# A hybrid decoder layer: the woven attention and recurrence stage with a step of its own for each part of a piece

## The edit

Inside a piece each part now has a constant of its own: the number of steps after 10n at which an engine does it. `turn(t, off)` gives the piece whose part with offset `off` is due at step t, `own_turn` the same for odd pieces only. Parts that stood behind one another in a step now stand several steps apart, and a piece extends over up to 23 steps (the mask at 22 and 23, the query rotation at 11, its transpose at 16, the gate at 18). Three things move between banks: v goes from `bX` to `bT`, and the query transpose, the gate and the mask go from `bT` to `bG`, behind the last read of gr. The eviction of the transposed keys goes from ScalarE (two ACTIVATEs, whose accumulator gave the block sums) to VectorE (one 128x512 operation and one 128x2), and the block sums come from four extra matmuls with one column. Of the 96 casts, the norm phase had 4, the woven stage 68, merge 10 and routing 14; now norm has none, the woven stage 71 (7 of them in the steps behind the last piece, each behind a wait for that step's scores), merge 8 and routing 17.

```diff
--- before.py
+++ after.py
@@ -405,8 +405,6 @@
                     if g >= 2:
                         e.wait_ge(*P.at("modrow", g - 2))
                     e.dma_start(out=wA[g % 2], in_=adw[:, :, 2 * D + g * 256:2 * D + (g + 1) * 256]).then_inc(*wa_in[g % 2].tick(g))
-                    if g % 4 == 3:
-                        cast_weights(e, g // 4)
 
             return pe, act, dve, pool, sp
 
@@ -441,10 +439,18 @@
             assert AR.off <= off_high
             AR.pop()
             bS = [pb[0], pb[1]]; bO = [pb[2], pb[3]]; bK, bT, bX, bG = pb[4], pb[5], pbtF[0], pbtF[1]
-            bTb = bT[:, :].bitcast(BF16)
+            bTb, bGb = bT[:, :].bitcast(BF16), bG[:, :].bitcast(BF16)
             N = 64
             SPAN = 80
             END = 9 * SPAN + 4
+
+            PX, PMB, PK, PQT, PV, PG, PR, PGATE, PI, PQ, PKT = 0, 22, 1, 16, 4, 5, 4, 18, 8, 6, 8
+            AER, AEG, AKSQ, AKR, AQR, AGS, AER2, AQSQ, ARR, AAA, AGE, AEG2 = 5, 8, 2, 4, 9, 5, 6, 6, 8, 9, 10, 11
+            AM, AG2, AW, AG3 = 11, 12, 13, 13
+            DKT, DMBT, DQN, DX, DW, DKSS, DV, DK, DGX, DQF, DH, DG1 = 9, 23, 10, 1, 12, 3, 4, 5, 14, 17, 15, 7
+            DGATE, DQSS = 19, 9
+            Y = 17
+            GQR, GXC, GU, GC_, GQT, GKR, GG, GT = 11, 3, 15, 4, 19, 6, 6, 9
 
             def chunks(g):
                 c0 = 8 * g + 4
...
                 return (hd, g - 1) if g else (hd - 1, 3)
 
+            def turn(t, off):
+                n, r = divmod(t - off, 10)
+                return n if r == 0 and 0 <= n < N else None
+
+            def own_turn(t, off):
+                n = turn(t, off)
+                return n if n is not None and n % 2 == 1 else None
+
             def piece(n):
                 return n // 8, n % 8
...
                     e.dma_start(out=dst, in_=src).then_inc(*small_in.tick("all"))
                 for t in range(END):
-                    n, d = t // 10, t % 10
-                    if d == 7 and own(n - 1):
-                        c, j = piece(n - 1)
-                        i = (n - 1) // 2
-                        e.wait_ge(*V.at("y", n - 1))
-                        e.dma_start(out=y_d[c * 128:(c + 1) * 128, own_cols(n - 1)], in_=yrb[i % 2]).then_inc(*yr_out[i % 2].tick(i))
+                    n = own_turn(t, Y + 1)
...
-                                e.wait_ge(*A.at("eg", n - 1))
-                            channels("x", n, bX, wx[c % 2])
+                    n = turn(t, PX)
+                    if n is not None:
+                        c, j = piece(n)
+                        if j == 0:
+                            e.wait_ge(*wrnn_in[c % 2].at(c))
+                        if n:
+                            e.wait_ge(*A.at("eg", n - 1))
+                        channels("x", n, bX, wx[c % 2])
+                    n = own_turn(t, PMB)
+                    if n is not None:
+                        e.wait_ge(*V.at("mball", n))
+                        for qt in range(4):
+                            m = e.transpose(bGb[0:16, qt * 128:(qt + 1) * 128], mball[:, qt, :], ident_bf)
+                        m.then_inc(*P.tick("mbT", n))
...
                         e.wait_ge(*V.at("yn", hd, g))
-                        if fill(n - 1):
-                            e.wait_ge(*A.at("kT", n - 1))
-                        if own(n - 2):
-                            e.wait_ge(*V.at("mbT", n - 2))
+                        if t < 8 * SPAN + 2:
+                            e.wait_ge(*V.at("kT", (t - PKT) // 10))
                         if hd or g:
                             e.wait_ge(*A.at("yT", *y_before(hd, g)))
                         for qt in range(4):
                             m = e.transpose(bTb[:, qt * 128:(qt + 1) * 128], yn[:, qt, :], ident_bf)
...
+                        c, j = piece(n)
                         if j == 0:
                             e.wait_ge(*wkvq_in[c % 2].at(c))
-                        if own(n - 1):
-                            e.wait_ge(*V.at("qn", n - 1))
-                        elif n:
-                            e.wait_ge(*V.at("k96", n - 1))
+                        if n:
+                            e.wait_ge(*V.at("qn" if own(n - 1) else "k96", n - 1))
                         project("k", n, bK, wk[c % 2])
...
-                                m = e.transpose(bT[:, qt * 128:(qt + 1) * 128], qn[:, qt, :], ident_f)
-                            m.then_inc(*P.tick("qT", n - 1))
-                        if fill(n):
-                            e.wait_ge(*V.at("xb", n))
-                            project("v", n, bX, wv[c % 2])
-                    if d == 4 and own(n):
+                    n = own_turn(t, PQT)
+                    if n is not None:
+                        e.wait_ge(*G.at("qrot", n))
+                        e.wait_ge(*V.at("gzx", n))
+                        for qt in range(4):
+                            m = e.transpose(bG[:, qt * 128:(qt + 1) * 128], qn[:, qt, :], ident_f)
+                        m.then_inc(*P.tick("qT", n))
+                    n = turn(t, PV)
+                    if n is not None:
+                        c, j = piece(n)
+                        if n:
+                            e.wait_ge(*V.at("kT", n - 1))
+                        for y in range(4):
...
+                    n = own_turn(t, PQ)
+                    if n is not None:
+                        e.wait_ge(*V.at("k96", n))
+                        project("q", n, bK, wq[n // 8 % 2])
+                    n = turn(t, PKT)
+                    if n is not None:
                         e.wait_ge(*G.at("krot", n))
                         e.wait_ge(*V.at("k96", n))
-                        if own(n - 1):
-                            e.wait_ge(*V.at("gb", n - 1))
-                        if own(n - 2):
-                            e.wait_ge(*V.at("mbT", n - 2))
-                        if y_turn(t - 7) is not None:
-                            e.wait_ge(*A.at("yT", *y_turn(t - 7)))
+                        e.wait_ge(*V.at("v", n))
                         for qt in range(4):
-                            m = e.transpose(bTb[:, qt * 128:(qt + 1) * 128], kbf[:, qt, :], ident_bf)
+                            e.transpose(bTb[:, qt * 128:(qt + 1) * 128], kbf[:, qt, :], ident_bf)
+                        for qt in range(4):
+                            m = e.matmul(bT[:, 256 + qt // 2:257 + qt // 2], lhsT=kbf[:, qt, :], rhs=ones_bf[:, 0:1],
...
+                    n = own_turn(t, AQR)
+                    if n is not None:
+                        e.wait_ge(*V.at("qss", n))
+                        e.activation(out=lnv2, in_=ssq2, func=AF.Ln, scale=1.0 / 128, bias=EPS).then_inc(*A.tick("qln", n))
+                        e.wait_ge(*A.at("qln", n))
+                        if n >= 3:
+                            e.wait_ge(*V.at("qn", n - 2))
+                        e.activation(out=rstd2, in_=lnv2, func=AF.Exp, scale=-0.5).then_inc(*A.tick("qrs", n))
+                    n = own_turn(t, AGS)
...
-                        if fill(n):
-                            e.wait_ge(*A.at("eg", n))
-                            e.activation(out=eg, in_=eg, func=AF.Ln, bias=1.0).then_inc(*A.tick("eg2", n))
-                            e.wait_ge(*P.at("kT", n))
-                            if j == 0:
-                                if c >= 1:
-                                    e.wait_ge(*P.at("gate", n - 1))
-                                if c >= 2:
-                                    e.wait_ge(*P.at("s", step_of(c - 2, 3, 31)))
-                            for b in range(2):
-                                m = e.activation(out=kT[c % 2][:, j * 512 + b * 256:j * 512 + (b + 1) * 256], in_=bTb[:, b * 256:(b + 1) * 256],
-                                                 func=AF.Copy, scale=kgc[:, 0:1], accum_out=kmT[:, 2 * j + b:2 * j + b + 1])
-                            m.then_inc(*A.tick("kT", n))
-                        if own(n):
...
+                    n = turn(t, DKT)
+                    if n is not None:
+                        c, j = piece(n)
+                        e.wait_ge(*P.at("kT", n))
+                        if j == 0:
+                            if c >= 1:
+                                e.wait_ge(*P.at("gate", n - 1))
+                            if c >= 2:
+                                e.wait_ge(*P.at("s", step_of(c - 2, 3, 31)))
+                        e.tensor_scalar(out=kT[c % 2][:, j * 512:(j + 1) * 512], in0=bTb[:, 0:512], scalar1=kgc[:, 0:1], scalar2=None, op0=ALU.mult)
+                        e.tensor_scalar(out=kmT[:, 2 * j:2 * j + 2], in0=bT[:, 256:258], scalar1=kgc[:, 0:1], scalar2=None,
+                                        op0=ALU.mult).then_inc(*V.tick("kT", n))
+                    n = own_turn(t, DMBT)
...
+                    n = own_turn(t, DGX)
+                    if n is not None:
+                        e.wait_ge(*A.at("gz3", n))
```

(128 more changed lines are left out.)

386 lines of the change are left out of this document (149 added, 237 removed).

## The program it belongs to

```python
def recurrent_branch(xr, gr, conv_w, conv_b, w_rg_a, b_rg_a, w_rg_x, b_rg_x, lru_lambda):
    B, S, _ = xr.shape
    xp = jnp.pad(xr, ((0, 0), (CONV_W - 1, 0), (0, 0)))
    xc = conv_b + conv_w[0] * xp[:, CONV_W - 1:CONV_W - 1 + S]
    for i in range(1, CONV_W):
        xc = xc + conv_w[i] * xp[:, CONV_W - 1 - i:CONV_W - 1 - i + S]
    xb = xc.reshape(B, S, RNN_BLOCKS, RNN_BW)
    r = jax.nn.sigmoid(jnp.einsum('bsnw,nwv->bsnv', xb, w_rg_a).reshape(B, S, D_RNN) + b_rg_a)
    ig = jax.nn.sigmoid(jnp.einsum('bsnw,nwv->bsnv', xb, w_rg_x).reshape(B, S, D_RNN) + b_rg_x)
    log_a = -LRU_C * r.astype(jnp.float32) * jax.nn.softplus(-lru_lambda.astype(jnp.float32))
    a = jnp.exp(log_a)
    mult = jnp.sqrt(-jnp.expm1(2.0 * log_a))
    mult = mult.at[:, 0].set(1.0)
    u = mult * (ig * xc).astype(jnp.float32)
    _, h = lax.associative_scan(_lin_combine, (a, u), axis=1)
    return h.astype(xr.dtype) * jax.nn.gelu(gr)


def moba_attention(q, k, v):  
    ...
    k_mean = jnp.mean(kp.astype(jnp.float32), axis=3)
    gate = jnp.einsum('bhsd,bhnd->bhsn', q.astype(jnp.float32), k_mean)
    gate = jnp.where(past, gate, -jnp.inf)
    _, sel = lax.top_k(gate, topk)
    ...
        p = jax.nn.softmax(jnp.concatenate([s_own, s_sel], axis=-1), axis=-1).astype(v.dtype)
    ...


def reference(x, c, positions, ada_w, ada_b, norm1_g, norm2_g, w_in, conv_w, conv_b,
              w_rg_a, b_rg_a, w_rg_x, b_rg_x, lru_lambda, q_norm_g, k_norm_g, b_gate,
              w_branch, w_out, w_router, b_router, w_up, b_up, w_down, b_down):
    B, S, D = x.shape
    split_at = [D_RNN, 2 * D_RNN, 2 * D_RNN + D_ATT, 2 * D_RNN + 2 * D_ATT, 2 * D_RNN + 3 * D_ATT]
    for l in range(DEPTH):
        mod = jax.nn.silu(c) @ ada_w[l] + ada_b[l]
        sh1, sc1, g1, sh2, sc2, g2 = jnp.split(mod[:, None, :], 6, axis=-1)
        h = rms_norm(x, norm1_g[l]) * (1.0 + sc1) + sh1
        proj = h @ w_in[l]
        xr, gr, q, k, v, gl = jnp.split(proj, split_at, axis=-1)
        y_rnn = recurrent_branch(xr, gr, conv_w[l], conv_b[l], w_rg_a[l], b_rg_a[l],
                                 w_rg_x[l], b_rg_x[l], lru_lambda[l])
        q = partial_rope(rms_norm(q.reshape(B, S, N_HEADS, HEAD_DIM), q_norm_g[l]), positions)
        k = partial_rope(rms_norm(k.reshape(B, S, N_HEADS, HEAD_DIM), k_norm_g[l]), positions)
        v = v.reshape(B, S, N_HEADS, HEAD_DIM)
        y_att = moba_attention(q.transpose(0, 2, 1, 3), k.transpose(0, 2, 1, 3),
                               v.transpose(0, 2, 1, 3))
        branches = jnp.stack([y_rnn, y_att], axis=2)
        z = jnp.einsum('bsgi,gid->bsgd', branches, w_branch[l])
        gates = jax.nn.sigmoid(gl.reshape(B, S, N_BRANCH, D_MODEL) + b_gate[l])
        mixed = jnp.sum(gates * z, axis=2) @ w_out[l]
        x = x + g1 * mixed
        h2 = rms_norm(x, norm2_g[l]) * (1.0 + sc2) + sh2
        x = x + g2 * moe_ffn(h2, w_router[l], b_router[l], w_up[l], b_up[l], w_down[l], b_down[l])
    return x

```

## Baseline

| what | value |
|---|---|
| time, median of 3 runs | 4125.37 us (4006.08 to 4243.84) |
| the profiled execution: its own time, its span | 4023.44 us, 4021.9 us |
| cores in that execution | 3978.2 to 4021.9 us, granted clock 0.851 to 0.854 |
| PE busy over the span | 3006.2 us (75%) |
| DVE, ACT, POOL busy | 1546.4, 1337.9, 1265.1 us (38%, 33%, 31%) |
| PE share of the chain that ended last | 63% |
| DMA | 605.43 MB, 151 GB/s mean |

### Its profile

The page is one execution under the profiler, slowest core; times in us unless marked ns, Lnnn a source line. Parts: engine busy times, 40 slices in busy tenths (PEclk is TensorE's granted clock), DMA queues, the critical chain, the costliest instruction groups (busy, mean ns, idle before and its releaser), DMA issues.

```text
span 4021.9 us, 58998 instructions; the slowest of 8 cores (3978.2 to 4021.9 us)
## 1 busy us (share of the span) xinstructions
PE 3006.2 (75%) x19295; PEld 1675.3 (42%) x19631; DVE 1546.4 (38%) x2940; ACT 1337.9 (33%) x2599; POOL 1265.1 (31%) x1387
## 2 busy tenths in 40 slices
PE   5444677788878788787568344444999999999997
PEld 5333444455555445453233122221444444444443
DVE  1223644444445444440122133332443444444443
ACT  0342555555555555564111011110222222222221
POOL 0002544343434343340100023333334343333332
PEclk9776888888888888886788666656999999999999
DMA  5768999665747474457995677727888997576676
GB/s 147 175 183 121 113 114 113 110 99 101 115 95 109 101 110 90 97 104 91 132 113 116 119 148 158 158 85 244 222 274 220 281 272 235 127 219 160 175 216 160
DMA packets 164375, 605.43 MB, mean 151 GB/s; under 512 B 75728, under 2 KB 109136, under 8 KB 149296
## 3 DMA queue, kind: packets, MB, share of 16 engines
q0 software_dynamic: 129968, 544.83, 66.8%
q1 hardware_dynamic: 29728, 44.22, 3.6%
q10 hardware_dynamic: 4384, 12.58, 1.0%
HBM read 1133.92 MB, written 288.10 MB: 354 GB/s over the span
## 4 chain that ended last, share of the span: by engine, by line
PE 63%; DMA 10%; issue 7%; DVE 7%; ACT 5%; POOL 5%; another core or an unknown queue 2%; SPq 0%; DVEq 0%; ACTq 0%; POOLq 0%
PE pg L1529 8%; PE pl L1540 8%; PE py L1514 8%; PE pbt L577 6%; PE py L571 5%; DMA arena<-x_seq 4%; PE pg L541 3%; PE pl L563 3%; DMA arena<-wupb_scr,widx_sb 3%; PE pbt L571 2%; PE pg L538 2%; PE pg L1143 2%; DVE arena L833 2%; PE pg L231 1%
## 5 line engine op out<-in xcount | busy, mean ns | idle before, releaser
L679 ACT ACTIVATE arena<-pg 128x512 bf16<-128x512 f32 (+3 forms) x640 | 360.8, 564 | 599.5 <-PE pg L541 544.0
L1529 PE MATMUL pg<-arena 128*128 128x512 bf16 x1487 | 350.6, 386 | 2.2 <-issue 0.6
L1514 PE MATMUL py<-arena 128*128 128x512 bf16 x1488 | 341.7, 379 | 3.4 <-ACT arena L1560 1.8
L1540 PE MATMUL pl<-arena 128*128 128x512 bf16 x1458 | 335.9, 379 | 6.6 <-issue 4.9
L563 PE MATMUL pl<-arena 128*128 128x129 bf16 x2368 | 258.9, 233 | 102.8 <-ACT arena L679 73.0
L1560 ACT ACTIVATE arena<-pbt 128x1024 bf16<-128x1024 bf16 x95 | 97.3, 1024 | 694.9 <-PE pbt L1504 687.9
L577 PE MATMUL pbt<-arena 128*128 128x512 bf16 x731 | 246.4, 492 | 45.1 <-DMA arena<-w_rg_x 27.6
L563 PEld LDWEIGHTS pl<-arena 128*128 128x128 bf16 x2368 | 175.6, 104 | 199.7 <-issue 175.6
L1485 POOL DMA_INDIRECT out<-arena x95 | 154.2, 1623 | 323.6 <-DMA out<-arena 214.6
L571 PE MATMUL py<-arena 128*128 128x128 bf16 x3072 | 226.2, 242 | 21.6 <-DVE arena L802 12.0
L1603 DVE TENSOR_SCALAR arena<-pl 128x1024 f32<-128x1024 f32 x95 | 116.4, 1225 | 319.9 <-PE pl L1540 305.0
(11 more groups left out here) (276 smaller groups left out, 5339.7 us busy)
## 6 DMA issues: line engine op xcount, KB each, us to landing
wupb_scr<-w_up POOLq DMA_DIRECT2D x64, 2048.0 KB, 17.3
wdnb_scr<-w_down POOLq DMA_DIRECT2D x32, 2048.0 KB, 18.1
arena<-x_seq SPq DMA_DIRECT2D x32, 512.0 KB, 5.9
arena<-ada_w POOLq DMA_DIRECT2D x16, 1024.0 KB, 11.8
arena<-w_in POOLq DMA_DIRECT2D x40, 256.0 KB, 13.7
arena<-x_seq ACTq DMA_DIRECT2D x16, 512.0 KB, 5.4
y_scr<-arena SPq DMA_DIRECT2D x64, 128.0 KB, 10.9
arena<-y_scr SPq DMA_DIRECT2D x8, 1024.0 KB, 23.1
```

The source lines that it names most:

```text
L679: e.activation(out=pT[(t + 1) % 4][:, 0:nq], in_=bS[(t + 1) % 2][:, 0:nq], func=AF.Exp, scale=SCALE).then_inc(*A.tick("exp", t + 1))
L1514: m = e.matmul(py[:, nb * 512:(nb + 1) * 512], lhsT=aT[:, k, :], rhs=wd(t, k, nb * 512), start=(k == 0), stop=(k == 7))
L1529: m = e.matmul(pg[:, nb * 512:(nb + 1) * 512], lhsT=xT[:, k, :], rhs=wu(t, k, nb * 512), start=False, stop=(k == 7))
L1540: m = e.matmul(pl[:, nb * 512:(nb + 1) * 512], lhsT=xT[:, k, :], rhs=wu(t, k, D + nb * 512), start=False, stop=(k == 7))
```

## On the chip

Change in run time: -4.6%.

The changed kernel took 3827.9 us (median of 4 executions, 3827.4 to 4061.9) against 4006.1 to 4243.8 us before. Either kernel has some executions up to 6% longer in which the cores of a die get a lower clock; without them the ratio is 0.954 (95% interval 0.951 to 0.957), 4.6% less time. The profiled execution took 3827.4 us, its span is 3825.9 us.

A forecast was written before the change was run, and what follows sets the result against it. The prediction took the casts' unchanged bytes, at about 113 GB/s a core, to cap the gain from fewer TensorE stops: 4020 - 105 (woven stage) - 35 (norm) - 10 (higher rate) = 3870 us, range 3740 to 3970.

The forecast's parts named there:

- the woven stage too large: Woven stage: at 113 GB/s its 155 MB from 400 to 1880 us need 1375 us instead of 1480, 105 us less.
- norm too small: Norm, with the DMA engines 69% busy, should lose some 35 us without its casts.
- merge at nothing: Merge: the forecast's sum had no term for time saved there.
- one link: Woven stage: head weights, then merge weights, queue behind the casts, so TensorE would wait for them; no size given.
- 290 us: Woven stage: 37 us a pair of pieces, 10 less than now, over 28 pairs woven with attention; not all would arrive.
- another 10 us: DMA rate: it may pass 113 GB/s by a few per cent, giving another 10 us.
- The strongest counter-case: Woven stage: in-order engines delay exponentials, or late head weights stop TensorE; about 4080 us; 0.14 within 2%, 0.06 slower.

## Afterwards

### Why the prediction was right

The prediction said 3870 us, 3740 to 3970, and faster by over 2%. It is 3827.9 us. Its way of reasoning was that the new order makes TensorE's work much shorter, but that the casts of the expert weights, whose bytes stay, would cap the gain. Both hold; three of its terms were mis-sized (the woven stage too large, norm too small, merge at nothing), and one link was another than it named.

- **The main cause.** The gain has two sources of about equal size. The new order of parts shortens the woven stage by 93 us with the casts placed as before, and by 111 us with them placed as after. The new placement takes 82 us from norm and 32 to 36 us from merge, and costs the woven stage 7 us in the new order and 25 us in the old one, 93 to 106 us net. With the old order and the new placement the kernel took 3940 us, with the new order and the old placement about 3940 us (3925 to 3973), with both 3828 us; the first two ran on a chip where the kernel before took 4052 us at its fastest instead of 4006, so the stages carry this split and not the whole times. What in the new order gives the gain, the offsets, the moves between banks or the key eviction on VectorE, no run separates.
- **What the order is worth unbound.** The prediction took 290 us from a clock of 0.86 and 10 us of stops a pair. With the woven stage's casts moved out of it, the old order took 1566 us for the stage and the new one 1243 us: 323 us. In the new one TensorE was then busy for 583.6 of 600 us at a clock of 0.99, against 485.0 of 600 us at 0.85 in the kernel before.
- **What the casts leave of it.** The prediction took 113 GB/s as what a core gets and concluded 105 us less for the woven stage. It had another 10 us for a rate a few per cent above that. Measured are 86 us less (1588.8 to 1502.9 us), with the DMA engines full at 115 GB/s from 258 to 1700 us. With 48 instead of 71 casts in the stage it took 1260 us, with none 1243 us: the first 48 cost next to nothing, the other 23 cost 242 us. That fits a limit of bytes per time: at 115 GB/s some 58 casts fit into 1243 us, and 13 more at 18.2 us each, for 2.1 MB, make 237 us (an estimate; no run lies in between). With only casts running and TensorE idle the rate was 109 GB/s. Each cast reads twice the bytes that it writes, since float32 becomes bfloat16, and the DMA rate counts the written ones: 113 GB/s of them is an estimate of 339 GB/s of memory traffic. The Trainium skill's page HBM Reference, section Specifications (TRN2), gives about 358 GB/s as a core's share when both cores of a pair stream; a third of that, 119 GB/s, is an estimate from that figure. The rate of 115 GB/s lies just below it. But the page of the profile counts 1134 MB read from HBM and 288 MB written, 372 GB/s over the whole span, which is above that share and isn't given by stage; and no run here had one core of a pair idle. So whether the memory or the DMA engines set the limit stays open.
- **The step that was off: which wait carries the limit.** The prediction had TensorE wait for late head weights and merge weights. The head weights did land later (51.1 us against 13.7 us), but they had been asked for early enough: TensorE waited for them once, 24.8 us at the stage's start (27.6 before), and for merge's weights 35.5 us (36.2 before). What held TensorE was the store of the attention's output: 57.7 us to land instead of 10.9, with two buffers, so from 400 to 1650 us ScalarE stood 156 us at them and TensorE 144 us behind ScalarE. With four buffers ScalarE's waits for them fell from 191 to 74 us over the whole stage, the head weights came to the fore (90 us), TensorE ended its part of the stage 82 us earlier, and the stage still ended no earlier (1775 against 1756 us), since the last store lay behind the same casts. The link named was wrong, the limit behind it right.
- **Norm, mis-sized.** The prediction had 35 us for it; it is 82. It reasoned from a mean DMA share of 69%, but norm goes by single loads with two buffers, and each of its four casts held up one load of x by 15 to 23 us (24.9, 27.7, 24.9 and 20.3 us in the chain, 4 to 6 us otherwise). In the old order with the new placement of casts, norm also ended at 253.6 us.
- **Merge, missed.** The prediction had nothing for it; it is 42 us. The loads of the third pair of y tiles stand beside two casts instead of three: TensorE's wait for them fell from 48.2 to 9.4 us. The placement alone, in the old order, took 36 us from merge.
- **Not all of it in the time.** Routing and experts took the same, 1770.9 and 1769.6 us in the mean of the cores. But the time is that of the slowest core, which lay 18 us above the mean before and 33 us after. No run isolates why, and it stays open.

The terms of the prediction were 105 + 35 + 10 = 150 us; measured are 86 + 82 + 42 + 1 = 211 us in the mean of the cores, and 196 us for the slowest. That the forecast came within 42 us is in part luck: the woven stage fell short of its 115 us by 29, while norm and merge gave 89 us that it didn't have.

The strongest counter-case, an engine standing at another piece's part while exponentials wait, didn't occur by itself: without casts in the stage, the new order left TensorE no wait for another engine's part of more than 20 us in total over the whole stage, the longest single one 2.5 us. It did occur through the stores.

### What to carry to other kernels

Before an engine's schedule is tightened, work out what the background traffic needs per unit of work at the new pace: here 2.4 MB a piece cost little at 23.7 us a piece (22 us of the whole stage), and at 115 GB/s they bind below 21 (estimates from 103 and 115 GB/s). Where such traffic can move, place it by what it holds up, not by average load: here norm, which loads through two buffers, lost some 20 us to each bulk transfer put into it, at 70% DMA use. And a wait that disappears with more buffers is only a gain if the transfer that the stage's end needs also comes sooner.

### What the runs showed of the hardware

**TensorE at half clock while fully busy.** In the changed kernel's steps with attention alone, behind the last piece, TensorE is busy almost without a gap and is granted half of its clock. The new order without woven casts, core 1, the last steps with pieces and then steps without them (columns: stretch, length, busy us of TensorE, its weight loads, VectorE, ScalarE and GpSimd, granted clock, DMA share, GB/s):

```profile
1340.00:1380.00 40.00, 39.80 (x401) 24.82 (x400) 23.11 (x43) 27.94 (x55) 20.14 (x26) 1.00 0.02 5
...
1420.00:1460.00 40.00, 37.90 (x165) 15.55 (x165) 1.40 (x6) 15.76 (x29) 0.00 (x0) 0.50 0.01 4
1460.00:1500.00 40.00, 40.00 (x159) 14.48 (x157) 0.00 (x0) 16.18 (x28) 0.00 (x0) 0.50 0.01 4
```

From 1460 to 1500 us it is busy for 40.0 of 40 us at 0.50, which is 1.2 of 2.4 GHz; 80 us earlier 39.8 of 40 us at 1.00. Some 30% of its matmul time there goes to matmuls with 16 of 128 rows in use (the mask, L547), and the products with the values have 129 columns. A step takes 1.5 us, and ScalarE, waiting for each score, isn't the limit (0.60 us busy, 0.91 idle). The changed kernel shows it too, 36.2 of 37 us busy at 0.50 from 1712 us on. The same steps can also run at the full clock, as the kernel before shows on core 0, with VectorE and GpSimd as good as idle:

```profile
1840.00:1860.00 20.00, 17.88 (x126) 8.24 (x129) 0.57 (x2) 12.30 (x23) 0.00 (x0) 1.00 0.97 109
1870.00:1930.00 60.00, 37.24 (x154) 14.34 (x156) 0.99 (x4) 16.46 (x28) 0.00 (x0) 0.50 0.29 50
```

There a step took 0.9 us at the full clock. So it isn't the mix of matmuls alone. In both runs the clock fell right behind short stops (of 1.2, 1.8 and 0.6 us from 1381 to 1389 us in the first, of 1.2 and 0.4 us from 1862 to 1865 us in the second), and it did not rise again in the steps that followed, gap or no gap. What decides it no run isolates; that a stretch without idle time can stay at half clock is shown.

**Two queues, one backlog.** A store of 128 KB on SyncE's queue landed in 1.9 us without casts, in 6.8 us with two thirds of them and in 57.7 us with all, though the casts were issued by another engine.
